# Router of a mixture-of-experts layer worked out tile by tile: own bank for each tile's logits, the norm's last operation by halves, the overflow flag after the first selection

**Trace summary.** One profiled execution on the slowest core, in us unless ns is written; L12 is line 12 of the kernel. 1 busy time (PEld: TensorE's weight loads), 2 busy tenths in 40 slices (PEclk: granted clock), 3 DMA queues, 4 the chain that ended last, 5 costly groups with the idle time before them and its releaser, 6 DMA issues.

```text
span 1819.5 us, 21776 instructions
## 1 busy us (share of the span) xinstructions
PE 1431.4 (79%) x9218; PEld 983.6 (54%) x9218; DVE 421.3 (23%) x883; ACT 442.8 (24%) x538; POOL 612.7 (34%) x493
## 2 busy tenths in 40 slices
PE   7999998776567657765766677565899899899997
PEld 7899985333133213321332133121798888799985
DVE  3994542000000000000000000001317444233202
ACT  3445631000000000000000000001347453544333
POOL 6895870000000000000000000002386958688892
PEclk9999998898898889888998889888799899899998
DMA  9353467999999999999999999999155343355550
GB/s 351 139 186 140 174 232 269 406 409 410 410 409 410 410 409 410 410 409 409 410 410 409 410 410 409 410 410 417 62 180 193 123 162 139 139 186 186 185 185 24
DMA packets 116579, 539.45 MB, mean 296 GB/s; under 512 B 4440, under 2 KB 8544, under 8 KB 108832
## 3 DMA queue, kind: packets, MB, share of 16 engines
q1 hardware_dynamic: 113232, 532.44, 74.9%
q0 software_dynamic: 1184, 3.94, 0.6%
q10 hardware_dynamic: 2096, 2.11, 0.4%
HBM read 537.41 MB, written 1.06 MB: 296 GB/s over the span
## 4 chain that ended last, share of the span: by engine, by line
PE 44%; DMA 41%; SPq 6%; DVE 3%; ACT 3%; POOL 2%; issue 1%; DVEq 0%; ACTq 0%
DMA ring<-in_w 40%; PE bank L562 35%; SPq L384 6%; PE bank L782 6%; POOL ring_parts L499 2%; ACT ring_parts L1027 1%; DVE rows_parts L1803 1%; PE bank L768 0%; DMA ring<-in_units 0%; PE bank L695 0%; DVE slab L1830 0%; PE bank L740 0%; PE bank L817 0%; PE bank L959 0%; ACT slab L1187 0%
## 5 line engine op out<-in xcount | busy, mean ns | idle before, releaser
L499 POOL TENSOR_TENSOR ring_parts<-ring,ring_parts 128x512 fp32r<-128x512 f32 x456 | 598.6, 1351 | 160.7 <-ACT ring_parts L1027 160.7
L782 PE MATMUL bank<-ring,slab 128*32 128x512 f32 x2016 | 335.5, 801 | 291.7 <-DMA ring<-in_w 290.8
L562 PE MATMUL bank<-slab_parts,ring_parts 128*128 128x256 f32 x3328 | 500.8, 285 | 10.9 <-POOL ring_parts L499 8.4
L562 PEld LDWEIGHTS bank<-slab_parts,ring_parts 128*128 128x128 f32 x3328 | 460.0, 194 | 15.5 <-POOL ring_parts L499 8.8
L782 PEld LDWEIGHTS bank<-ring,slab 128*32 128x32 f32 x2016 | 66.3, 133 | 560.1 <-DMA ring<-in_w 371.5
L514 POOL TENSOR_TENSOR slab_parts<-slab,slab_parts 128x1088 fp32r<-128x1088 f32 x1 | 2.5, 2485 | 946.1 <-ACT slab_parts L1177 946.1
L1027 ACT ACTIVATE ring_parts<-ring 128x2048 fp32r<-128x2048 f32 x114 | 211.9, 1911 | 201.1 <-PE bank L562 201.1
L562 PE MATMUL bank<-rows_parts,ring_parts 128*128 128x256 f32 x752 | 188.6, 287 | 0.0
L562 PE MATMUL bank<-ring_parts,slab_parts 128*128 128x512 f32 (+1 forms) x672 | 162.3, 392 | 11.1 <-issue 5.2
L1737 DVE TENSOR_TENSOR slab<-slab,bank 128x512 f32<-128x512 f32 x16 | 11.0, 687 | 611.3 <-PE bank L782 611.3
L562 PEld LDWEIGHTS bank<-ring_parts,slab_parts 128*128 128x128 f32 x672 | 127.7, 192 | 38.7 <-issue 5.9
(11 more groups left out here) (289 smaller groups left out, 851.3 us busy)
## 6 DMA issues: line engine op xcount, KB each, us to landing
ring<-in_w SPq DMA_DIRECT2D x190, 2048.0 KB, 23.6
ring<-in_units SPq DMA_DIRECT2D x59, 2048.0 KB, 7.9
slab<-in_w SPq DMA_DIRECT2D x2, 2048.0 KB, 12.1
ring<-in_units SPq DMA_DIRECT2D x2, 1024.0 KB, 8.9
slab<-bias_scratch ACTq DMA_DIRECT2D x2, 1024.0 KB, 5.7
slab<-in_xT SPq DMA_DIRECT2D x1, 1024.0 KB, 5.2
rows<-in_ln_g POOLq DMA_DIRECT2D x2, 512.0 KB, 16.4
slab<-in_x SPq DMA_DIRECT2D x1, 1024.0 KB, 5.1
```

Of the source, the lines that this page charges most:

```text
L499: ins = g.tensor_tensor(r32(w_q), w_q, r32(high_q), ALU.subtract)
L562: return mm(out_, l, r, start=start and first, stop=stop and last)
L782: last = mm(b[CAP * j:CAP * j + CAP, :], xg[:, c, CAP * j:CAP * j + CAP], wt[:, j, i, :], start=c == 0, stop=c == DC - 1, tile_position=(0 ...
```

**Old kernel.**

| what | value |
|---|---|
| median of 3 runs (lowest to highest) | 1819.99 us (1817.11 to 1826.1) |
| the profiled execution's time, its span | 1821.22 us, 1819.5 us |
| TensorE matmul busy | 1431.4 us, 79% |
| VectorE, ScalarE, GpSimd busy | 23%, 24%, 34% |
| chain that ended last, by engine | PE 44%, DMA 41%, SyncE's queue 6%, DVE 3%, ACT 3%, POOL 2% |
| the chain's largest parts | load of `in_w` into the ring 40%, products of line 562 35% |
| granted clock from 280 to 290 us, over the span | 0.64, 0.917 |
| DMA rate, slices 8 to 28 of 40 | 406 to 417 GB/s |

**Task.**

```python
x = layer_norm(DEEPNORM_ALPHA * x + mix, ln1_g[l], ln1_b[l])
ffn = hier_moe(x, ...)                 # 8 groups of 8 experts
# inside hier_moe
g_prob = jax.nn.softmax(g_logits, axis=-1)
_, g_sel = lax.top_k(g_logits, 1)
e_logits = jnp.take_along_axis(e_all, g_sel[:, :, None], axis=1)[:, 0]
top_v, top_i = lax.top_k(e_logits, TOP_K)          # TOP_K = 2
weights = g_w * jax.nn.softmax(top_v, axis=-1)
expert = g_sel * EXPERTS_PER_GROUP + top_i
...
hdn = jax.nn.silu(xb @ w1[e]) * (xb @ w3[e])
return hdn @ w2[e]
```

**Modification.** Each tile's logits get a bank of their own (`lg0`, `lg1`). The norm is a function `first_norm(t)` whose last operation is split into two halves of 512 channels, each with its own count, and TensorE transposes each half when it is ready. ScalarE copies a tile's two transposes directly after that tile's square root, not after both roots. The logits' first four products wait only for the first copy. The selection is a function `routes(t)`, called for tile 0 and then for tile 1. The flag's comparison stands after the first `choose`, with a semaphore `over_ready` that its readers wait for.

```diff
-    names += ["x1t0", "x1t1", "lg", "x1t2", "x1t3", "pos"]
+    names += ["x1t0", "x1t1", "lg0", "x1t2", "x1t3", "lg1", "pos"]
...
-            pool.wait_ge(S("x1_ready"), TT)
+            pool.wait_ge(S("x1_ready"), 2 * TT)
...
-                turn(tok(0), [f"x1t{j}" for j in range(4)], "x1_ready", tiles=(t,))
-                wait_read(pe, f"x1t{2 * t}", f"x1t{2 * t + 1}")
-                if t == 0:
-                    o = take_bank("lg")
+                for k in range(2):
+                    pe.wait_ge(S("x1_ready"), 2 * t + k + 1)
+                    o = take_bank(f"x1t{2 * t + k}")
+                    for i in range(4):
+                        c = 4 * k + i
+                        last = nc.tensor.transpose(o[:, P * i:P * i + P], tok(0)[:, t, P * c:P * c + P], ident[:])
+                    full(last, f"x1t{2 * t + k}")
+                o = take_bank(f"lg{t}")
                 for c in range(DC):
-                    last = mm(o[:, 128 * t:128 * t + 72], chan(1)[:, c, P * t:P * t + P], w_route[:, c, :],
+                    if c % 4 == 0:
+                        wait_read(pe, f"x1t{2 * t + c // 4}")
+                    last = mm(o[:, 0:72], chan(1)[:, c, P * t:P * t + P], w_route[:, c, :],
                               start=c == 0, stop=c == DC - 1)
-            full(last, "lg")
+                full(last, f"lg{t}")
...
-            pe.wait_ge(S("mask_ready"), 1)
+            pe.wait_ge(S("mask_ready"), TT)
...
-            wait_read(pe, "pos", "lg")
-            pe.wait_ge(S("x1_ready"), TT)
+            wait_read(pe, "pos", "lg1")
+            pe.wait_ge(S("x1_ready"), 2 * TT)
...
-            for j in range(4):
-                t, k = divmod(j, 2)
-                o = wait_full(act, f"x1t{j}")
-                read(A(chan(1)[:, 4 * k:4 * k + 4, P * t:P * t + P], o[:].rearrange("p (c n) -> p c n", c=4), ACT.Copy),
-                     f"x1t{j}")
-
-            act.wait_ge(S("gtop_ready"), TT)
-            for t in range(TT):
+                for k in range(2):
+                    o = wait_full(act, f"x1t{2 * t + k}")
+                    read(A(chan(1)[:, 4 * k:4 * k + 4, P * t:P * t + P], o[:].rearrange("p (c n) -> p c n", c=4),
+                           ACT.Copy), f"x1t{2 * t + k}")
+
+            for t in range(TT):
+                act.wait_ge(S("gtop_ready"), t + 1)
                 A(e_exp[:, t, :], logit[:, t, 0:NG], ACT.Exp, bias=small[:, 30 + t:31 + t],
                   accum_out=small[:, 32 + t:33 + t]).then_inc(S("gsum_ready"), 1)
-            act.wait_ge(S("ediff_ready"), 1)
-            A(small[:, 36:38], small[:, 34:36], ACT.Exp).then_inc(S("ratio_ready"), 1)
+                act.wait_ge(S("ediff_ready"), t + 1)
+                A(small[:, 36 + t:37 + t], small[:, 34 + t:35 + t], ACT.Exp).then_inc(S("ratio_ready"), 1)
...
+            def first_norm(t):
+
+                x1, mean, rs = tok(0), small[:, 16 + 2 * t:17 + 2 * t], small[:, 22 + t:23 + t]
+                st = small[:, 160 + 12 * t:172 + 12 * t].rearrange("p (a b) -> p a b", a=2)
+                halves_ = [slice(0, 512), slice(512, 1024)]
+                for u, cut in enumerate(halves_):
+                    o = wait_full(dve, f"mix{u}_{t}")
+                    read(tt(x[:, t, cut], x[:, t, cut], o[:], ALU.add), f"mix{u}_{t}")
+                    wait_read(dve, f"mix{u}_{t}")
+                    v.bn_stats(st[:, u, :], x[:, t, cut]).then_inc(S("ln_bn"), 1)
+                dve.wait_ge(S("ln_bn"), 2 * t + 2)
+                v.bn_aggr(small[:, 16 + 2 * t:18 + 2 * t], st).then_inc(S("ln_stats"), 1)
+                dve.wait_ge(S("ln_stats"), t + 1)
+                for cut in halves_:
+                    stt(x1[:, t, cut], x[:, t, cut], mean, rows[:, 2, cut], ALU.subtract, ALU.mult
+                        ).then_inc(S("ln_a"), 1)
+                dve.wait_ge(S("ln_std"), t + 1)
+                v.reciprocal(rs, small[:, 20 + t:21 + t]).then_inc(S("ln_rstd"), 1)
+                dve.wait_ge(S("ln_rstd"), t + 1)
+                for u, cut in enumerate(halves_):
+                    dve.wait_ge(S("ln_a"), 2 * t + u + 1)
+                    stt(x1[:, t, cut], x1[:, t, cut], rs, rows[:, 0, cut], ALU.mult, ALU.add
+                        ).then_inc(S("x1_ready"), 1)
+
+            def routes(t):
+
+                n = 10 * t
+                o = wait_full(dve, f"lg{t}")
+                read(tt(logit[:, t, :], o[:, 0:72], b_route[:], ALU.add), f"lg{t}")
+                wait_read(dve, f"lg{t}")
+                v.max(g_top[:, t, :], logit[:, t, 0:NG]).then_inc(S("route_step"), 1)
+                dve.wait_ge(S("route_step"), n + 1)
+                v.max_index(g_idx[:, t, :], g_top[:, t, :], logit[:, t, 0:NG]).then_inc(S("route_step"), 1)
+                ts(small[:, 30 + t:31 + t], g_top[:, t, 0:1], -1.0, None, ALU.mult).then_inc(S("gtop_ready"), 1)
+                dve.wait_ge(S("route_step"), n + 2)
+                gi = small[:, 38 + t:39 + t]
+                v.tensor_copy(gi, g_idx[:, t, 0:1]).then_inc(S("route_step"), 1)
+                dve.wait_ge(S("route_step"), n + 3)
+                ts(onehot[:, t, :], numbers[:, 0:NG], gi, None, ALU.is_equal).then_inc(S("route_step"), 1)
+                dve.wait_ge(S("route_step"), n + 4)
+                tt(picked[:, t, :, :], logit[:, t, NG:].rearrange("p (g i) -> p i g", g=NG),
+                   onehot[:, t:t + 1, :].broadcast_to([P, EPG, NG]), ALU.mult).then_inc(S("route_step"), 1)
+                dve.wait_ge(S("route_step"), n + 5)
+                v.tensor_reduce(e_log[:, t, :], picked[:, t, :, :], AX_X, ALU.add).then_inc(S("route_step"), 1)
+                dve.wait_ge(S("route_step"), n + 6)
+                v.max(e_top[:, t, :], e_log[:, t, :]).then_inc(S("route_step"), 1)
+                dve.wait_ge(S("route_step"), n + 7)
+                v.max_index(e_idx[:, t, :], e_top[:, t, :], e_log[:, t, :]).then_inc(S("route_step"), 1)
+                tt(small[:, 34 + t:35 + t], e_top[:, t, 1:2], e_top[:, t, 0:1], ALU.subtract
+                   ).then_inc(S("ediff_ready"), 1)
+                dve.wait_ge(S("route_step"), n + 8)
+                ef, ex = small[:, 156 + 2 * t:158 + 2 * t], small[:, 184 + 2 * t:186 + 2 * t]
+                v.tensor_copy(ef, e_idx[:, t, 0:2]).then_inc(S("route_step"), 1)
+                dve.wait_ge(S("route_step"), n + 9)
+                stt(ex, gi.broadcast_to([P, 2]), float(EPG), ef, ALU.mult, ALU.add).then_inc(S("route_step"), 1)
+                dve.wait_ge(S("route_step"), n + 10)
+                for i, m in enumerate((mask_a, mask_b)):
+                    ts(m[:, t, :], numbers[:], ex[:, i:i + 1], None, ALU.is_equal).then_inc(S("mask_half"), 1)
+                dve.wait_ge(S("mask_half"), 2 * t + 2)
+                tt(mask[:, t, :], mask_a[:, t, :], mask_b[:, t, :], ALU.add).then_inc(S("mask_ready"), 1)
...
-                layer_norm([x[:, t, 0:512], x[:, t, 512:1024]], tok(0), t, rows[:, 2, :], rows[:, 0, :], 16, 20, 0).then_inc(S("x1_ready"), 1)
-            dve.wait_ge(S("x1_ready"), TT)
-            dve.wait_ge(S("small_landed"), 16 * SMALL_LOADS)
-            o = wait_full(dve, "lg")
-            for t in range(TT):
-                ins = tt(logit[:, t, :], o[:, 128 * t:128 * t + 72], b_route[:], ALU.add)
-            read(ins, "lg")
-            wait_read(dve, "lg")
...
+            first_norm(0)
+            first_norm(1)
...
+            routes(0)
+            routes(1)
...
-            v.tensor_reduce(small[:, 26:27], o[:, 128:192], AX_X, ALU.max).then_inc(S("route_step"), 1)
-            dve.wait_ge(S("route_step"), 31)
-            read(ts(over[:], small[:, 26:27], float(CAP), None, ALU.is_gt), "pos")
-
-            dve.wait_ge(S("route_step"), 31)
+            read(v.tensor_reduce(small[:, 26:27], o[:, 128:192], AX_X, ALU.max), "pos")
+            dve.wait_ge(S("route_step"), 28)
...
             choose(0, 0)
+            wait_read(dve, "pos")
+            ts(over[:], small[:, 26:27], float(CAP), None, ALU.is_gt).then_inc(S("over_ready"), 1)
             weigh(0)
```

More of the change, by code:

```diff
@@ L421, in _ @@
                 stream_group(it, it)
-            wait_read(sp, "pos")
+            sp.wait_ge(S("over_ready"), 1)
             more = sp.value_load(over[0:1, 0:1], min_val=0, max_val=1)
@@ L617, in as_turned, with turn @@
                 return {4 * k: lambda k=k: wait_read(pe, f"{x}t{k}", f"{x}t{2 + k}") for k in range(2)}
-            def turn(src, tasks, ready, done=0, tiles=(0, 1)):
-                for t in tiles:
+            def turn(src, tasks, ready, done=0):
+                for t in range(TT):
                     pe.wait_ge(S(ready), done + t + 1)
@@ L849, in _ @@
             combine(GROUPS - 1, ends=True)
+            pe.wait_ge(S("over_ready"), 1)
             more = pe.value_load(over[0:1, 0:1], min_val=0, max_val=1)
@@ L1152, in take_y @@
                 A(y_sb[:, 0:512], low_bank[:], ACT.Copy).then_inc(S("y0_copied"), 1)
-            wait_read(act, "lg")
+            wait_read(act, "lg1")
```

(24 more changed lines are left out.)

**After the run.** New time over old: 0.9965, so close to no change.

The changed kernel took 1813.72 us (median of 8 runs, 1810.49 to 1816.11) against 1819.22 us (8 runs, 1817.11 to 1826.1): ratio 0.9965, 95% interval 0.9951 to 0.9979. That is 5.5 us or 0.3% less, with 3.8 to 8.9 us inside the interval.

A forecast was written before the change was run, and what follows sets the result against it. The prediction took the expert-weight load to bound the kernel, with the router ahead of it, so router savings count once. Gather 1.3 to 5.3 us earlier by clock, likeliest 3.5: 1820.0 - 3.5 = 1816.5 us, range 1811 to 1821.

The forecast's parts named there:

- the gain put as likeliest, 3.5 us: Whole kernel: likeliest saving from the shorter router path, 1820.0 - 3.5 = 1816.5 us.
- The router stands ahead of a load-bound stage: Router ahead of the experts' weight load: with all six ring slots full, its saving is the whole effect, once, undivided.
- Tile 1's logits end at 285.2 us with the full clock, at 287.4 with the low one: Router, TensorE: end of tile 1's logits, 289.6 us before, forecast at either clock level.
- The full-clock case: Router with TensorE at full clock: tile 1's logits end at 285.2 us, gather starts about 5.3 us earlier.
- the cases (1.3 and 5.3 us): Start of gather: about 1.3 us earlier with the low clock, about 5.3 us earlier with the full clock.
- Tile 0's selection takes about 3.1 us behind tile 1's transposes: Router, VectorE: tile 0's selection runs during tile 1's transposes; tile 1's ends near 289 to 290.6, 4 to 5 us earlier.
- The alpha passes now bind: TensorE ahead of the position products: alpha passes, 5.39 us before, end near 293.7 (low clock) or 288.7 (full clock).
- The overflow flag taken out of the chain is 0.1 us: Router's chain ahead of gather: taking the flag out of it saves 0.1 us.
- The way to the slower side: Gather and first gate products: shifted work puts the low clock over them, giving back more than the path wins; 1823 us.
- Gather's 7.87 us is mostly the low clock: Gather behind the router: mostly at low clock; at tile 0's rate about 4 us, a further gain not counted on.
- its halves, for which the forecast had 0.6 us: Norm of tile 1 ahead of TensorE: split into halves, it lets the transposes start about 0.6 us earlier.

**Why the prediction was right, and where its steps missed.**

The forecast was 1816.5 us, within 1811 to 1821, and most likely no change beyond 0.5%. Measured were 1813.72 us against 1819.22, 0.3% less. The place and the direction were right; two steps and the size were not: the gain put as likeliest, 3.5 us, lies outside the measured interval of 3.8 to 8.9 us around 5.5, and only the width of the range holds the result.

**The main cause** is TensorE's clock: 2.7 of the 6.1 us by which the path got shorter, and 1.5 us more at the gate products behind it. In the kernel before, TensorE stood idle for 2.88 us ahead of the router's products, and 1.5 us after it was back at work the granted clock fell to 1.2 GHz (0.59 on average from 281 to 290 us), and tile 1's transposes, its logits and the alpha passes ran slow. In the changed kernel it idled 0.34 and 0.87 us there and the clock stayed at 2.4 GHz. With 22 useless transposes put in that idle stretch of the kernel before, and no other work changed, the path from the last residual addition to the first gather product fell from 20.1 to 17.4 us and the time by 3.7 us. In the changed kernel, with the old norm alone put back, the clock fell again and the path rose from 14.0 to 17.6 us; 12 useless transposes in that kernel's idle stretch kept the clock, brought the path down to 14.9 and the time from 1816.9 to 1813.2 us. With the old order of copies or the selection in pairs put back alone the clock stayed, so of the parts tried it is the norm that holds it. The Trainium skill, "TensorE: Matmul & The Clock Gate", Part 1, says that the clock gate follows how busy the engine has been of late. The traces agree, since added work kept the clock up in both kernels.

**Point by point.**

- *The router stands ahead of a load-bound stage, so its saving passes whole to the end, once.* This held in the main. The first ring reload (the first load of expert weights that waits for a freed slot) came 7.6 us earlier, counted from the last residual addition. From that reload to the end the eight traces took 1506.9 to 1509.8 us, a spread of 2.9 us against gains of up to 7.6 at the reload. Over the seven kernels that differ from the one before, the gain in the median goes with the gain in that reload: 0.7 us of time for 0.6, 3.7 for 2.6, 2.7 for 4.0, 5.3 for 6.5, 6.4 for 6.6, 5.7 for 7.4 and 5.5 for 7.6. That is 30 us for 35 in all, a little less than whole; each single gain of the reload lies within the 95% interval of its time or, in two cases (4.0 and 7.4), at its edge.
- *Tile 1's logits end at 285.2 us with the full clock, at 287.4 with the low one.* They ended at 284.1, and 0.8 us of that is an earlier start of the stretch. The full-clock case was right to 0.3 us. The term that was mis-sized is the likeliest gain, 3.5 us, which lay about midway between the cases (1.3 and 5.3 us): the clock stayed whole. With the full clock I had forecast gather 5.3 us earlier; measured were 6.1 us of shorter path, and 7.6 at the reload. That 5.3 is so near to the 5.5 us of the medians is in part luck.
- *Tile 0's selection takes about 3.1 us behind tile 1's transposes.* It took 3.3 us (281.24 to 284.54), behind transposes and logits of tile 1, which ended 0.4 us before it. Tile 1's masks ended at 287.75, 6.0 us earlier counted from the residual addition, where 3.9 to 5.5 were forecast. VectorE had no wait for another engine from the residual addition to these masks, so its chain, and no longer TensorE, sets this path. With the selection put back in pairs the path was 1.1 us longer.
- *The alpha passes now bind.* They did not. The alpha passes (the products that start the accumulators) took 3.65 us and ended just ahead of the masks; the position products waited 0.20 us for the masks. By the forecast's own figures, too, they bound only with the low clock (their end at 293.7, the masks at 290.6) and not with the full one (288.7, the masks at 289). They held up the position products clearly only with the old norm put back and the clock low, by 0.9 us.
- *The overflow flag taken out of the chain is 0.1 us.* From the masks' end to gather it is 2.91 us against 3.05, so yes.
- *The way to the slower side: the low clock over all of gather and the first gate products, 1823 us.* It did not come. The clock was low for a part of gather (0.72 on average from 290 to 296 us), which cost nothing, since gather took 7.88 us as before, and the gate products ran at 1.00.
- *Gather's 7.87 us is mostly the low clock, and at tile 0's rate it would be about 4.* This was wrong. The granted clock over it was 0.79, so low for less than half of it. It takes 7.88 us after the change, and a later gather of the same kernel, with a granted clock of 1.00 throughout, 7.89. What the profile shows in place of the clock are its weight loads. They fill 7.71 of the 7.87 us, at a mean of 335 ns at either clock level, where the logits' loads of the same shape take 192 at the full clock. They read every eighth channel of a token, 32 bytes apart. The Trainium skill, "SBUF — State Buffer", in its note on cachelines, says that an access that crosses to a new 16-byte line pays a penalty; the longer load agrees in direction, but no run here changed the stride.
- *A gain that the sum did not have.* The first 32 gate products (the first of the experts' products behind gather) took 5.34 us at a clock of 0.67 and take 3.64 at 1.00, which frees the first slot 1.5 us sooner. So of the 7.6 us at the reload, some 2.7 are the clock for tile 1 and 1.5 the clock at the gate.

Of the 6.1 us of path, 2.7 are the clock (the useless transposes in the kernel before), 1.0 the norm's new order and its halves (the old norm with the clock kept), 1.1 the selection by tile and 0.2 the copy order (each put back alone). The other 1.1 us show only when the parts are together. The norm does more than its halves, for which the forecast had 0.6 us: each half's statistics now follow its residual addition, so tile 1's square root starts 1.7 us after the last residual addition instead of 2.4.

**Open.** The gate products were slow in the kernel before and in both runs built on it, and fast in all five built on the change, the one with the old norm among them. Which part of the change does that was not separated. Nor is it shown what the clock did in the executions that were not traced; that the useless transposes saved time holds over 11 of them, though.

**What to carry to other kernels.**

A short wait of TensorE ahead of a serial chain can cost more than its own length (with the old norm put back, filling 1.3 of 2.1 us of idle time gave 2.6 us of path): look at the granted clock and at the duration of the same products in the stretch behind it, and test with products whose result nobody reads before rearranging anything. Where a stage behind is bound by a load that waits for the first slot to come free, a microsecond of the serial part ahead of it counts once and nearly in full (30 us of time for 35 us of reload, summed over seven kernels here). A group of products that takes the same time at both clock levels, as gather does here with 7.87 to 7.89 us, will not gain from the clock; look at its weight loads before pricing a faster one. And when one engine's stretch gets shorter, see which engine sets the path then: here it is VectorE, so a further gain ahead of the masks lies in its chain.

**What was not expected of the hardware.**

- Ahead of tile 1 the clock fell after idle stretches of 2.88 us, of 0.79 and 1.62 us, and of 0.34 and 2.12 us, and stayed after one of 1.78 us. In all eight traces it fell once more at gather, behind an idle stretch of 1.5 to 1.7 us: in seven of them 0.6 to 2.3 us after gather had begun, with the kernel before with its useless transposes as the exception, where it fell within the idle stretch. No single length of idle stretch tells the cases apart. The 16 logits products of tile 1 took 3.66 or 1.98 us by it.
- 2.56 us of added transposes made the kernel 3.7 us faster.
- A 128x128 weight load with elements 32 bytes apart took 335 ns on average, at a granted clock of 1.00 as at the mixed clock of the kernel before; a contiguous one of the same shape (the logits') took 192 ns at 1.00.
